# Local heads' attention woven with half-width projections and the index search, indexed heads behind

## Chip, core and metric

One core of a Trainium2 chip. The time is device microseconds of one execution; three executions of the kernel before took 2336.25, 2338.60 and 2347.31 us (median 2338.6).

## What is computed

One layer of an encoder over 1024 tokens of width 1024, all in float32. The change lies in its mixer, which the reference gives as (cut):

```python
proj = h @ W_in          # columns: a_q a_k a_v (512 each), i_q (512), i_k (64), i_w (8), b_q b_k b_v (512 each)
# rope on a_q, a_k, i_q, i_k, b_q, b_k
# group A, 8 heads of 64, indexed:
rel   = relu(einsum('bthd,bsd->bths', q_idx, k_idx))
score = einsum('bth,bths->bts', w_idx * w_scale, rel)       # inadmissible keys: -inf
_, sel = top_k(score, 256)                                  # 256 keys for each query
out_a = softmax(q @ k_sel * scale) @ v_sel
# group B, 4 heads with two softmax maps of 64 and values of 128, local (no selection):
attn  = prob[0] - lam * prob[1]
out_b = rms_norm(attn @ v) * subln_g * (1 - lambda_init)
h = layer_norm(alpha * h + concat(out_a, out_b) @ W_o)
# then a router over 64 experts, a shared expert, routed experts, a second norm, a gated embedding
```

A query sees the keys of its own and of earlier chunks of 64. In row tile t (128 queries) a score or logits row so has n = 128(t+1) keys. Row tiles 0 and 1 have no more than 256 keys and need no search.

## The kernel before

Each engine has a program of its own, and semaphores tie them together; nothing is scheduled at run time but what they wait for. There are eight row tiles of 128 tokens (NT = 8). The mixer goes in three parts.

*Index queries and keys.* The first two groups of columns (qi, 512, and ki with the head weights, 72) are projected, rotated on VectorE and turned with the embedding norm beside it, up to 103 us.

*Search and projections* (list `mixed`). For row tiles t = 2 to 7 an "index" step makes the scores of eight heads: TensorE `logit` products of qiT and kiT, two heads at a time in the two halves `lg[0]` and `lg[1]`, relu on ScalarE into two buffers `rel` (L837), weighed and added on VectorE (L1407, L1409). VectorE then runs 32 rounds, each `max` (L1415) and `match_replace` (L1416), which mark the 256 largest, and one operation turns the marks into an additive mask (L1417). Between the index steps TensorE makes the 48 products of the six other groups of columns (va, vb, qa, ka, kb, qb, each 512 wide, `project`, L985: eight products of 128 rows, each as two passes), 4, 6, 8, 9 and 11 behind the first five index steps and the rest behind the sixth. Their results lie in turn in the banks `pa[0]` and `pa[1]`; ScalarE copies them out (L785), GpSimd rotates q and k (L644 to L647), TensorE turns them (`turn_rot`, L961), ScalarE copies the turned blocks (L755). The weights of a group come in one load of 2 MB into one of two slots `w_sl`.

*Attention* (list `order`). 64 tasks: in each row tile four of the indexed group (two heads each) and four of the local group (two maps of one head), alternating A, B, A, B. A task is: logits (L1041; for B also L1047, L1049 for the last chunk), read on VectorE (`read_a`, L1641: mask added, maximum; `read_b`, L1651: maximum), two exponentials on ScalarE (L851), for B a combination of the two maps on VectorE (`combine`, L1659 to L1662), transposes of the probabilities in groups of four blocks (`turn_group`), a copy by ScalarE, and the product with the values (L1064) two groups later, into `pa[0]` for A and `pa[1]` for B. Turned blocks lie in a ring of RING = 4. On each engine the parts stand in the order of the list; the turns of a task come behind the logits of the next one. Row tile t - 1 is finished inside row tile t: sums over both groups, the norm of the local heads, eight turns of `mix`, the output projection (L1162, 32 passes), residual and layer norm on VectorE (L1673, L1318, L1700) with a power on GpSimd (L625), turns of the rows, the router (L1174). SP stores the rows and loads the next `h_in`, and fills 4 MB of `y_slots` for each row tile.

Behind the last task the shared expert runs with the routing, from 1020 us, and then the routed experts.

Of the kernel before, what the change touches and what calls it, by code (L numbers as in the profile page):

```python
# [19 lines left out]
ALU = mybir.AluOpType  # L20
# [38 lines left out]
RING = 4  # L59
# [3 lines left out]
GROUPS = [("qi", C_QI, 512), ("ki", C_KI, 72), ("va", C_VA, 512), ("vb", C_VB, 512),  # L63
          ("qa", C_QA, 512), ("ka", C_KA, 512), ("kb", C_KB, 512), ("qb", C_QB, 512)]
# [4 lines left out]
def build(nc, x, p, positions, ln_emb_g, ln_emb_b, w_in, w_o, lq1, lk1, lq2, lk2, subln_g, ln1_g, ln1_b,  # L69
# [23 lines left out]
    with ctx:  # L93
# [20 lines left out]
        w_sl = [at(8192, KC, 512), at(12288, KC, 512)]  # L114
        raw = [at(16384, 512), at(16896, 512)]
# [3 lines left out]
        qiT = qbT = at(20992, 4, S)  # L119
        kiT = at(25088, S)  # L120
        qaT, kaT, kbT = at(26112, 4, S), at(30208, 4, S), at(34304, 4, S)
# [7 lines left out]
        prob = [at(8192 + 1024 * i, 1024) for i in range(4)]  # L129
        pT = [at(12288 + 512 * i, 4, P) for i in range(RING)]  # L130
        mix = at(14336, D)
        mixT = at(15360, KC, P)
        h_in = at(16384, D)
        h1 = at(17408, D)
        g1, b1 = at(18432, D), at(19456, D)
        sq = at(20480, BH, P)
        wr = at(25088, KC, NE)
        rl = at(25600, NT, NE)
# [43 lines left out]
        w_shu, w_shd = at(26112, UW, name="shared_up"), at(30720, DW, name="shared_dn")  # L182
# [106 lines left out]
        mix_rdy = sem("mix_ready")  # L289
# [85 lines left out]
        TASKS = [(t, k % 2, k // 2) for t in range(NT) for k in range(2 * BH)]  # L375
        NTK = len(TASKS)
        LAST_A, LAST_B = 2 * BH - 2, 2 * BH - 1
# [6 lines left out]
        GROUPS_T = [(i, g) for i in range(NTK) for g in range((len(pieces(i)) + 3) // 4)]  # L384
        gid_of = {ig: n for n, ig in enumerate(GROUPS_T)}

# [3 lines left out]
        def after_values(i):  # L390

            return gid_of[i, n_groups(i) - 1] + 1

        def task(t, k):
            return t * 2 * BH + k

        MIX_AT, ROWS_AT = 5, 7
        order = []
        for i, (t, b, c) in enumerate(TASKS):
            k = 2 * c + b  # L400
            order.append(("logits", i))
            if t and k == MIX_AT:
                order.append(("mix", t - 1))
            if t and k == ROWS_AT:
                order.append(("rows", t - 1))
            for g in range(n_groups(i - 1) if i else 0):
                if g == n_groups(i - 1) - 1:
                    if t and k == MIX_AT:
                        order.append(("out", t - 1))
                    if t and k == ROWS_AT:  # L410
                        order.append(("router", t - 1))
                order.append(("group", gid_of[i - 1, g]))
        order += [("group", gid_of[NTK - 1, g]) for g in range(n_groups(NTK - 1))]
        order += [("values", len(GROUPS_T) - 2), ("values", len(GROUPS_T) - 1), ("turn", 0), ("shared", 0)]
        order += [("mix", NT - 1), ("out", NT - 1), ("shared", 1), ("rows", NT - 1), ("router", NT - 1)]
        order += [("shared", b) for b in range(2, SHB)]
        N_IDX = 6 * 8
# [10 lines left out]

        free_after, out_after, owner = {}, {}, [("relu", N_IDX - 1)] * 2 + [("relu", N_IDX)] * 2
        for what, i in order:  # L430
            if what == "logits":
                for j in range(2):
                    free_after[i, j] = [owner[q] for q in bank_numbers(i, j)]
                for j in range(2):
                    for q in bank_numbers(i, j):
                        owner[q] = ("exp", 2 * i + j + 1) if TASKS[i][1] else ("read", i + j + 1)
            if what == "out":
                both = (2, 3) if i == NT - 1 else (0, 1)
                out_after[i] = [owner[q] for q in both]
                for q in both:  # L440
                    owner[q] = ("out", i + 1)
        N_RC = 12
        T_LN = 2 * NT
        T_PROJ = NT * len(ROPED)

        def rows_turned(t):

            return 2 * (t + 1) + 2 * max(0, t - 2)

        def rot_turned(r):  # L450

            return (2 * min(r // 2 + 3, NT) if r < 2 * NT else T_LN) + r + 1

        def product_of(g, t):

            return 2 * t + g if g < 2 else g * NT + t

        def rotated_of(g, t):
            return 2 * t + g if g < 2 else ROPED.index(g) * NT + t


        BETWEEN = (4, 6, 8, 9, 11)
        rest = [(g, t) for g in range(2, NGR) for t in range(NT)]
        mixed = []
        for t in range(2, NT):
            mixed.append(("index", t, None))
            m = BETWEEN[t - 2] if t < NT - 1 else len(rest)
            mixed += [("project", g, t_) for g, t_ in rest[:m]]
            rest = rest[m:]
        assert not rest and sum(BETWEEN) <= 5 * NT  # L470

        turned_at, u = {}, T_LN + T_PROJ
        for what, i in order:
            if what == "group":
                u += 1
                turned_at["group", i] = u
            if what == "mix":
                u += 2
                turned_at["mix", i] = u
            if what == "rows":  # L480
                u += 2
                turned_at["rows", i] = u
# [7 lines left out]
        T_ALL = u  # L490

        @block.sync
        def _(sp):
# [17 lines left out]
            for g, (_, c0, n) in enumerate(GROUPS[1:], 1):  # L511
                if g >= 2:
                    sp.wait_ge(pj_rdy, NT * max(g - 1, 2))
                sp.dma_start(w_sl[g % 2][:, :, 0:n], w_in_k[:, :, c0:c0 + n]).then_inc(w_in_s[g % 2], 16)
# [8 lines left out]
            sp.wait_ge(t_out, T_LN + T_PROJ)  # L523
# [15 lines left out]
            sp.wait_ge(l_rdy, N_IDX + 2 * (NTK - 1))  # L539
# [73 lines left out]
        def _(pool):  # L613
# [17 lines left out]
            n_rot = 2 * NT  # L631
            for g in ROPED[2:]:
                for t in range(NT):
                    u = (ROPED.index(g)) * NT + t
                    src, dst = raw[u % 2].rearrange("p (h j c) -> p h j c", j=2, c=HALF), rot[u % 2].rearrange("p (h j c) -> p h j c", j=2, c=HALF)
                    tmp = rot2.rearrange("p (h j c) -> p h j c", j=2, c=HALF)
                    pool.wait_ge(pj_out, g * NT + t + 1)
                    pool.wait_ge(t_rdy, T_LN + u - 1)
                    pool.wait_ge(rot_rdy, u)
                    if u == n_rot:  # L640
                        pool.wait_ge(rope_rdy, 2)
                    cb = cosd[:, t, :].rearrange("p (j c) -> p j c", j=2).unsqueeze(1).broadcast_to([P, 8, 2, HALF])
                    sb_ = sind[:, t, :].rearrange("p (j c) -> p j c", j=2).unsqueeze(1).broadcast_to([P, 8, 2, HALF])
                    pool.tensor_tensor(dst, src, cb, ALU.mult).then_inc(rope_own2, 1)  # L644
                    pool.tensor_tensor(tmp, src[:, :, ::-1, :], sb_, ALU.mult).then_inc(rope_own2, 1)
                    pool.wait_ge(rope_own2, 2 * (u - n_rot + 1))
                    pool.tensor_tensor(dst, dst, tmp, ALU.add).then_inc(rot_rdy, 1)  # L647
            for t in range(NT):
                rsqrt(t + 1, (ms, sq_rdy), rms, rms_rdy)
                rsqrt(NT + t + 1, (vareps[:, 0, :], var_rdy), rs[:, 0, :], rstd_rdy)  # L650
# [95 lines left out]
        def _(act):  # L746
# [25 lines left out]
            def copy_out(g, t):  # L772
                name, c0, n = GROUPS[g]
                u = product_of(g, t)
                act.wait_ge(pj_rdy, u + 1)
                if name[0] == "v":
                    dst = (va if name == "va" else vb)[:, t, :]
                else:
                    r = rotated_of(g, t)
# [3 lines left out]
                if name == "va" and t == 0:  # L783
                    act.wait_ge(h_st, 16 * NT)
                act.activation(dst, pa[u % 2][:, 0:n], ACT.Copy).then_inc(pj_out, 1)  # L785

            def turned(g, t):
                name, ts = GROUPS[g][0], slice(t * P, (t + 1) * P)
                turn_out(kiT[:, ts] if name == "ki" else dstT[name][:, :, ts])
# [39 lines left out]
            last = None  # L829
            for what, a, t in mixed:  # L830
                if what == "index":
                    n = P * (a + 1)
                    for u in range(8 * (a - 2), 8 * (a - 1)):
                        act.wait_ge(l_rdy, u + 1)
                        if u >= 2:
                            act.wait_ge(rel_used, u - 1)
                        act.activation(rel[u % 2][:, 0:n], lg[u % 2][:, 0:n], ACT.Relu).then_inc(l_act, 1)  # L837
# [961 lines left out]
```

## Time and profile before

| | |
|---|---|
| profiled execution | 2343.56 us (span 2341.9) |
| TensorE busy | 2108.9 us, 90% |
| VectorE busy | 1619.3 us, 69% |
| ScalarE, GpSimd busy | 931.7, 396.7 us |
| index queries and keys | 0 to 103.0 us |
| search and projections | to 545.3 |
| attention, to the end of the seventh output product | to 983.9 |
| to the first turn of the shared stage | to 1020.1 |
| shared and routed experts, end | 1321.8 us more |

A busy share is a mean over all stages; the granted clock is TensorE's share of full speed, and 0.50 is 1.2 GHz, 1.00 is 2.4 GHz. The window of an engine's row gives start and length in us; what stands in brackets is the time that the engine was idle before it, and who released it.

### The profile page before, as it was taken

The numbers are of one execution on the slowest core, as the hardware profiler recorded it, in microseconds if no ns is written. First come the engines' busy times: TensorE is split into PE (matmuls) and PEld (weight loads), VectorE is DVE, ScalarE is ACT, GpSimd is POOL, SyncE is SP. The second block draws the span as 40 slices with busy tenths as digits, with TensorE's granted clock in tenths as the row PEclk, the third lists the DMA queues.
The fourth block names the chain that finished last, engine by engine and source line by source line (L and its number), as shares of the span: only waits on it lengthen the run. The fifth ranks groups of instructions, "written<-read, shape, count | busy, mean of one in ns | idle before, by whom it ended". The sixth has DMA issues, their size and how long they took to land.

```text
span 2341.9 us, 30877 instructions
## 1 busy us (share of the span) xinstructions
PE 2108.9 (90%) x9070; PEld 1451.0 (62%) x9071; DVE 1619.3 (69%) x2606; ACT 931.7 (40%) x1441; POOL 396.7 (17%) x421
## 2 busy tenths in 40 slices
PE   7978998896889999978899999999999999994997
PEld 4533444344666777744477778888888777783443
DVE  7588999796444555524667786767666777877995
ACT  2211112212233444411157675666555666661111
POOL 0000144341000000000011111111111111113662
PEclk9988999996788999988889999999999999997999
DMA  4201110004222222054269897878776998978772
GB/s 179 99 0 36 36 36 14 23 0 175 90 90 90 91 90 91 8 189 155 90 221 353 311 340 261 313 276 293 293 256 237 326 346 290 344 266 313 262 272 86
DMA packets 92382, 423.92 MB, mean 181 GB/s; under 512 B 17424, under 2 KB 18576, under 8 KB 66832
## 3 DMA queue, kind: packets, MB, share of 16 engines
q1 hardware_dynamic: 53856, 301.24, 35.3%
q0 software_dynamic: 23472, 67.14, 8.9%
q10 hardware_dynamic: 14976, 54.53, 5.7%
q8 instruction: 45, 0.74, 0.1%
q14 instruction: 33, 0.27, 0.0%
HBM read 374.10 MB, written 100.66 MB: 203 GB/s over the span
## 4 chain that ended last, share of the span: by engine, by line
PE 66%; DVE 20%; DMA 6%; issue 4%; ACT 3%; POOL 1%; POOLq 0%; SPq 0%; ACTq 0%; DVEq 0%
PE logit L1214 20%; PE logit L1226 10%; PE acc L985 9%; DVE at L1416 5%; PE logit L1162 5%; DVE at L1415 5%; PE turn L961 4%; PE acc L1064 4%; PE turn L1111 3%; DVE acc L1766 3%; PE logit L1041 3%; PE logit L1080 2%; DMA raw_up<-in_w_exp_up 2%; DMA y_slots<-at 2%; PE logit L1016 1%
## 5 line engine op out<-in xcount | busy, mean ns | idle before, releaser
L985 PE MATMUL acc<-at,at 128*128 128x512 f32 (+1 forms) x1024 | 411.8, 558 | 0.0
L1572 DVE TENSOR_TENSOR lo_up<-raw_up,hi_up 128x1024 fp32r<-128x1024 f32 x256 | 296.5, 1220 | 103.3 <-ACT hi_up L804 103.3
L985 PEld LDWEIGHTS acc<-at,at 128*128 128x128 f32 x1024 | 184.1, 192 | 203.3 <-issue 203.3
L804 ACT ACTIVATE hi_up<-raw_up 128x1024 fp32r<-128x1024 f32 x256 | 249.9, 1048 | 54.4 <-DMA raw_up<-in_w_exp_up 27.4
L755 ACT ACTIVATE at<-turn 128x512 f32<-128x512 f32 (+4 forms) x232 | 122.3, 534 | 282.7 <-PE turn L961 263.1
L1214 PE MATMUL logit<-hi_up,xT_hi 128*128 128x512 f32 x768 | 204.4, 409 | 25.2 <-issue 24.3
L1214 PE MATMUL logit<-hi_up,xT_lo 128*128 128x512 f32 x768 | 195.3, 396 | 0.0
L1214 PE MATMUL logit<-lo_up,xT_hi 128*128 128x512 f32 x768 | 191.0, 391 | 0.0
L961 PE MATMUL turn<-at,at 128*128 128x128 f32 x792 | 137.4, 301 | 56.5 <-DVE at L1323 17.5
L679 POOL COPY at<-idx_all 128x1 uint32 (+1 forms) x99 | 46.2, 467 | 832.4 <-PE turn L1111 721.2
L785 ACT ACTIVATE at<-acc 128x512 f32<-128x512 f32 x64 | 35.3, 551 | 355.8 <-PE acc L985 355.8
L1415 DVE MAX8 at<-at 128x8 f32<-128x384 f32 (+5 forms) x192 | 171.9, 895 | 6.6
L1214 PEld LDWEIGHTS logit<-hi_up,xT_hi 128*128 128x128 f32 x768 | 139.4, 191 | 56.9 <-issue 30.5
L1416 DVE MATCH_REPLACE8 at<-at,at 128x384 f32<-128x384 f32 (+5 forms) x192 | 168.2, 876 | 0.0
L961 PEld LDWEIGHTS turn<-at,at 128*128 128x128 f32 x792 | 100.7, 156 | 105.0 <-issue 52.6
L1214 PEld LDWEIGHTS logit<-hi_up,xT_lo 128*128 128x128 f32 x768 | 144.3, 188 | 33.5
L1214 PEld LDWEIGHTS logit<-lo_up,xT_hi 128*128 128x128 f32 x768 | 145.0, 189 | 31.7
L900 ACT ACTIVATE at<-logit 128x1024 f32<-128x1024 f32 x97 | 99.6, 1027 | 158.9 <-DMA y_slots<-at 108.4
L1546 DVE TENSOR_TENSOR at<-at,logit 128x256 f32<-128x256 f32 x104 | 43.3, 417 | 155.3 <-ACT at L793 155.1
L1572 DVE TENSOR_TENSOR lo_dn<-raw_dn,hi_dn 128x1024 fp32r<-128x1024 f32 x128 | 150.4, 1216 | 0.3
L1562 DVE TENSOR_TENSOR xT_lo<-turn,xT_hi 128x512 fp32r<-128x512 f32 x194 | 124.6, 683 | 10.1 <-ACT xT_hi L810 10.1
L804 ACT ACTIVATE hi_dn<-raw_dn 128x1024 fp32r<-128x1024 f32 x128 | 128.6, 1060 | 3.1 <-DMA raw_dn<-in_w_exp_down 3.1
(223 smaller groups left out, 3414.4 us busy)
## 6 DMA issues: line engine op xcount, KB each, us to landing
raw_up<-in_w_exp_gate SPq DMA_DIRECT2D x64, 1024.0 KB, 8.8
raw_up<-in_w_exp_up SPq DMA_DIRECT2D x64, 1024.0 KB, 10.9
raw_dn<-in_w_exp_down SPq DMA_DIRECT2D x64, 1024.0 KB, 7.9
y_slots<-at ACTq DMA_DIRECT2D x104, 512.0 KB
at<-in_w_in SPq DMA_DIRECT2D x7, 2048.0 KB, 7.8
at<-in_x SPq DMA_DIRECT2D x8, 512.0 KB, 8.0
h_emb<-at SPq DMA_DIRECT2D x8, 512.0 KB, 2.6
at<-in_w_o SPq DMA_DIRECT2D x1, 4096.0 KB, 12.9
```

The lines of the kernel that those rows point to most:

```text
L755: act.activation(dst, src, ACT.Copy).then_inc(t_out, 1)
L804: act.activation(hi[:, h], raw_w[:, h], ACT.Copy).then_inc(hi_rdy, 1)
L900: act.activation(y_sb, lg[1][:, :], ACT.Copy).then_inc(y_out, 1)
L961: m = pe.transpose(tp[tu[0] % 2][0:s_.shape[1], j * P:j * P + P], s_, idn)
L985: m = pe.matmul(pa[u % 2][:, 0:n], hT[:, k, t * P:(t + 1) * P], w_sl[g % 2][:, k, 0:n], start=(k == 0), stop=(k == KC - 1))
L1162: m = pe.matmul(out_bank(i)[:, c * 512:(c + 1) * 512], mixT[:, k, :], wo[:, k, c * 512:(c + 1) * 512], start=(k == 0), stop=(k == KC - 1))
L1214: m = pe.matmul(lg[0][:, 0:2 * ED].rearrange("p (j f) -> p j f", j=2), x_[:, k, :], up_v(w[j])[:, :, k, :], start=(c == 0), stop=(c == 3 * ...
L1226: m = pe.matmul(lg[1][:, c * 512:(c + 1) * 512], h_[:, j, :], dn_v(w[place])[:, j, c * 512:(c + 1) * 512], start=(i == 0), stop=(i == 5))
L1415: link(dve.max(m8, score[t]))
L1416: link(dve.match_replace(score[t], m8, score[t], TAKEN))
L1562: dve.tensor_tensor(xTl[:, 4 * b:4 * b + 4, :], tp[b].rearrange("p (a b) -> p a b", b=P), xTh[:, 4 * b:4 * b + 4, :], ALU.subtract).then_i ...
L1572: dve.tensor_tensor(lo[:, h], raw_w[:, h], hi[:, h], ALU.subtract).then_inc(done, 1)
```

## The change

The two lists become one, `order`, with entries for each engine.

- The groups of columns come as qi, ki, vb, kb, qb (512 wide), and then va, ka, qa in two halves of 256 columns each: 24 wide products and 48 half ones. The half ones use the one bank `pa[0]` (TensorE waits for the copy of the product just before), and each half has its own load of 1 MB into `w_hf`.
- The first section holds the index steps 2, 3, 4 and 5 with 6, 7, 8 and 3 wide products behind them. Of row tile 5's 32 rounds, 10 stand here.
- The woven stage holds the 32 local tasks. Each has one round of the search between its reads and its combination and one or two behind it (22 rounds over tasks 0 to 7, index step 6 and 32 rounds over tasks 8 to 19, index step 7 and 32 rounds over 20 to 31), one half product, and a second one if its number is odd. The local rows are summed, normed and scaled here and kept in place of the queries (`qbT`).
- The indexed stage holds the 32 indexed tasks, and in it the output projections of row tiles 0 to 6 and the rows and routers of 0 to 5, those one row tile later than before.
- Buffers move; RING is 3; `mix` holds the indexed half only; the probabilities of indexed tasks alternate between two pairs of buffers.

```diff
-RING = 4
+RING = 3
-GROUPS = [("qi", C_QI, 512), ("ki", C_KI, 72), ("va", C_VA, 512), ("vb", C_VB, 512),
-          ("qa", C_QA, 512), ("ka", C_KA, 512), ("kb", C_KB, 512), ("qb", C_QB, 512)]
+GROUPS = [("qi", C_QI, 512), ("ki", C_KI, 72), ("vb", C_VB, 512), ("kb", C_KB, 512), ("qb", C_QB, 512),
+          ("va", C_VA, 256), ("va", C_VA + 256, 256), ("ka", C_KA, 256), ("ka", C_KA + 256, 256),
+          ("qa", C_QA, 256), ("qa", C_QA + 256, 256)]
+FIRST_HALF = 5
...
-        TASKS = [(t, k % 2, k // 2) for t in range(NT) for k in range(2 * BH)]
+        TASKS = [(t, 1, c) for t in range(NT) for c in range(BH)] + [(t, 0, c) for t in range(NT) for c in range(AH // 2)]
...
+        products = [(g, t) for g in range(2, FIRST_HALF) for t in range(NT)]
+        for a, rounds, n in ((2, 32, 6), (3, 32, 7), (4, 32, 8), (5, 10, 3)):
+            order += [("index", a), ("rounds", rounds)]
+            add_products(n)
+        order.append(("turn_rot", *last.pop()))
+        products = [(g, t) for g in range(FIRST_HALF, NGR) for t in range(NT)]
+        left = 22
+        for s in range(NB):
+            if s in (8, 20):
+                order.append(("index", 6 if s == 8 else 7))
+                left = 32
+            t, c = s // BH, s % BH
+            behind = {8: 8, 20: 20, NB: NB}[min(q for q in (8, 20, NB) if q > s)] - s
+            now = (left + behind - 1) // behind
+            left -= now
+            order.append(("logits", s))
+            order += [("rounds", 1), ("exp", s, 0)]
+            if s % 2:
+                add_products(1)
+            order += [("values", n) for n in (groups_of(s - 1) if s else [])]
+            if t and c == 0:
+                order.append(("b_sums", t - 1))
+            order.append(("exp", s, 1))
+            add_products(1)
+            order.append(("combine", s))
+            if t and c == 0:
+                order.append(("b_norm", t - 1))
+            if t and c == 1:
+                order.append(("b_scale", t - 1))
+            order.append(("rounds", now - 1))
+            order += [("group", n) for n in groups_of(s)]
...
+        for i in range(NB, NTK):
+            t, _, c = TASKS[i]
             order.append(("logits", i))
+            due = [("exp", i, 0), ("exp", i, 1)]
+            if t and c == 1:
+                add_values()
+                order.append(("a_sums", t - 1))
+            if t and c == 2:
+                order.append(("mix", t - 1))
+            if t and c == 3:
+                order.append(("scale", t - 1))
+            if t > 1 and c == 0:
+                order.append(("rows", t - 2))
...
             def project(g, t):
...
-                    pe.wait_ge(pj_out, u - 1)
+                    pe.wait_ge(pj_out, u - 1 if g < FIRST_HALF else u)
...
                 if what == "mix":
-                    pe.wait_ge(mix_rdy, i + 1)
-                    for b in range(2):
-                        turn([mix[:, (4 * b + j) * P:(4 * b + j + 1) * P] for j in range(4)], ident)
+                    pe.wait_ge(suma_read, i + 1)
+                    pe.wait_ge(bs_rdy, i + 1)
+                    turn([mix[:, j * P:(j + 1) * P] for j in range(4)], ident)
+                    turn([qbT[:, j, i * P:(i + 1) * P] for j in range(4)], ident)
...
             def logits(i):
...
+                if i == 0:
+                    pe.wait_ge(t_out, B_TURNED)
+                if i == NB:
+                    pe.wait_ge(t_out, A_TURNED)
```

## Rows read from the trace of the kernel before

**Rows 1.** The page, part 2: granted clock of TensorE in 40 slices, in tenths.

```profile
PEclk9988999996788999988889999999999999997999
```

**Rows 2.** Stretches (us): busy time of each engine with instructions, then clock, DMA share, GB/s.

```profile
103.00:545.30 442.30, 392.31 (x1058) 175.99 (x1058) 397.55 (x634) 80.04 (x131) 120.61 (x96) 0.94 0.09 32
545.30:597.75 52.45, 38.36 (x180) 30.94 (x180) 29.84 (x108) 17.04 (x67) 1.03 (x1) 0.50 0.44 163
597.75:656.13 58.38, 51.26 (x228) 35.79 (x229) 24.03 (x69) 16.61 (x48) 1.57 (x2) 0.75 0.26 90
...
899.70:970.09 70.39, 68.41 (x433) 53.00 (x432) 37.57 (x69) 32.71 (x63) 1.56 (x2) 0.98 0.22 75
...
983.90:1020.10 36.20, 21.48 (x174) 18.88 (x172) 17.68 (x30) 10.91 (x20) 1.56 (x2) 0.85 0.68 248
...
103.00:216.00 113.00, 87.17 (x208) 36.32 (x208) 98.97 (x223) 17.93 (x33) 0.00 (x0) 0.84 0.15 54
```

**Rows 3.** VectorE in time: start, length, line, operation, shapes, [idle before, releaser]. Search and first read.

```profile
283.48 0.62 DVE L1407 TENSOR_SCALAR at<-at,at 128x768 f32<-128x768 f32 x1
...
294.12 0.96 DVE L1415 MAX8 at<-at 128x8 f32<-128x768 f32 x1
...
296.17 0.96 DVE L1415 MAX8 at<-at 128x8 f32<-128x768 f32 x1
...
453.39 1.58 DVE L1407 TENSOR_SCALAR at<-at,at 128x1024 f32<-128x1024 f32 x1 [5.19 <-ACT at L837]
...
470.48 1.23 DVE L1415 MAX8 at<-at 128x8 f32<-128x1024 f32 x1
...
473.06 1.23 DVE L1415 MAX8 at<-at 128x8 f32<-128x1024 f32 x1
...
553.94 0.29 DVE L1641 CUSTOM_DVE_ANT_0 at<-logit,at 128x128 f32<-128x128 f32 x1
```

**Rows 4.** TensorE in time: projections, and the first local logits.

```profile
38.76 1.90 PE L985 MATMUL acc<-at,at 128*128 128x72 f32 x16
...
298.23 7.03 PE L985 MATMUL acc<-at,at 128*128 128x512 f32 x16
305.10 0.60 PE L961 MATMUL turn<-at,at 128*128 128x128 f32 x4
...
543.95 0.66 PE L961 MATMUL turn<-at,at 128*128 128x128 f32 x4 [4.16 <-POOL at L647]
...
546.76 1.11 PE L1049 MATMUL logit<-at,at 1*128 1x64 f32 x4
```

**Rows 5.** TensorE in time: attention, an output product, and the first turn of the shared stage.

```profile
621.73 1.97 PE L961 MATMUL turn<-at,at 128*128 128x128 f32 x8 [3.25 <-DVE at L1700]
...
957.43 1.99 PE L1041 MATMUL logit<-at,at 64*128 64x512 f32 x8
959.35 0.66 PE L961 MATMUL turn<-at,at 128*128 128x128 f32 x4
...
962.06 1.95 PE L1041 MATMUL logit<-at,at 64*128 64x512 f32 x8
...
964.69 1.09 PE L961 MATMUL turn<-at,at 128*128 128x128 f32 x8
...
970.09 13.95 PE L1162 MATMUL logit<-at,at 128*128 128x512 f32 x32
...
1020.09 1.97 PE L961 MATMUL turn<-at,rows 128*128 128x128 f32 x8 [13.57 <-DMA rows<-h_mix]
```

**Rows 6.** VectorE's groups by shape, 103 to 1007: busy us, mean ns, idle before.

```profile
L1651 DVE TENSOR_REDUCE at<-logit 128x1 f32<-128x1024 f32 x8 | 9.7, 1218 | 4.7 <-PE logit L1049 4.7
...
L1662 DVE SCALAR_TENSOR_TENSOR at<-at,at,at 128x1024 f32<-128x1024 f32 x4 | 5.1, 1284 | 0.1
...
L1651 DVE TENSOR_REDUCE at<-logit 128x1 f32<-128x128 f32 x8 | 2.3, 289 | 5.2 <-PE logit L1049 5.2
...
L1662 DVE SCALAR_TENSOR_TENSOR at<-at,at,at 128x128 f32<-128x128 f32 x4 | 1.4, 352 | 0.1
```

More of the change, by code:

```diff
@@ L413, in build @@
[L413 to L417, printed above, removed]
+        GROUPS_T = [(i, g) for i in range(NTK) for g in range(n_groups(i))]
+        gid_of = {ig: n for n, ig in enumerate(GROUPS_T)}
@@ L419, in out_bank @@
+        for n in groups_of(NTK - 1):
+            add_group(n)
+        add_values()
+        order += [("a_sums", NT - 1), ("rows", NT - 2), ("router", NT - 2), ("turn", 0), ("shared", 0)]
+        order += [("mix", NT - 1), ("out", NT - 1), ("mixed", NT - 1), ("scale", NT - 1), ("shared", 1)]
+        order += [("rows", NT - 1), ("router", NT - 1)] + [("shared", b) for b in range(2, SHB)]
         def out_bank(t):
@@ L458, in rotated_of @@
[L458 to L470, printed above, removed]
@@ L476, in build @@
                 turned_at["group", i] = u
-            if what == "mix":
+            if what in ("mix", "rows"):
                 u += 2
[L479 to L482, printed above, removed]
+                turned_at[what, i] = u
             if what == "router":
@@ L653, in _ @@
+            for what, i, *more in order:
+                if what == "project" and i in ROPED:
+                    rope(i, more[0])
+                if what == "b_norm":
+                    rsqrt(i + 1, (ms, sq_rdy), rms, rms_rdy)
+                if what == "mixed":
+                    rsqrt(NT + i + 1, (vareps[:, 0, :], var_rdy), rs[:, 0, :], rstd_rdy)
             pool.wait_ge(h1_rdy, NT)
@@ L852, in exponential @@
                                accum_out=ssum[t % 2][:, col:col + 1]).then_inc(e_rdy, 1)
-            due = []
-            for what, i in order:
-                if what == "logits":
-                    while due:
-                        exponential(*due.pop(0))
-                    due = [(i, 0), (i, 1)]
+            for what, i, *more in order:
+                if what == "index":
+                    relu(i)
+                if what == "project":
+                    copy_out(i, more[0])
+                if what == "turn_rot":
+                    turned(i, more[0])
+                if what == "exp":
+                    exponential(i, more[0])
                 if what == "group":
@@ L1140, in _ @@
             assert T_ALL % 2 == 0
-            for what, i in order:
+            for what, i, *more in order:
+                if what == "index":
+                    index_scores(i)
+                if what == "project":
+                    project(i, more[0])
+                if what == "turn_rot":
+                    turn_rot(i, more[0])
                 if what == "logits":
```

408 lines of the change are left out of this document (218 added, 190 removed).

## Prediction

> **What bounds the kernel now.** I read the page first, then the stretches, then two engines in order of time. The page gives TensorE 90% busy, VectorE 69%, and a granted clock that dips to 0.6 and 0.7 in slices 10 and 11 (526 to 643 us), and else only once near the end [rows 1]. The stretches show why [rows 2]. Index search and projections last 442.3 us (103.0 to 545.3) with TensorE busy 392 and VectorE 398: the two are nearly level. The first row tiles of attention are poor: 52.5 us at a granted clock of 0.50 (the 1.2 GHz level) with TensorE busy 38, then 58.4 us at 0.75; the row tiles near the end run at 0.97 to 1.00 with 2 us idle in 70. From 1020 us on nothing is touched, 1321.8 us.
>
> VectorE works through the search block by block, block 5 from 283.48, block 7 from 453.39, and is through when the first attention logits are read, at 553.94 [rows 3]. So before, VectorE is the pacer to 554, and then TensorE, with its stalls, to the end of the seventh output projection at 983.9.
>
> **What TensorE's part costs at full clock, and so the stalls.** A 512-wide product is 16 passes in 6.87 us (298.23 to 305.10), 0.43 each [rows 4]. In the last row tile an indexed pair of heads takes 1.92 for logits (957.43 to 959.35), and two groups of turn and values follow in 2.71, so 1.33 to 1.36 each [rows 5]. Of its groups it has four. A local head pair takes 2.63 (962.06 to 964.69) and has two groups. With m = t+1 blocks of keys I fit logits 0.2 + 0.215m (indexed), 0.85 + 0.215m (local), and 0.333 a turned block, 2m or m of them. Up to 983.9 the indexed tasks then hold 119 us (31 logits, 279 of 288 blocks), the local ones 103, seven output products of 13.8 [rows 5] 97 and 3 more for the first at low clock, their turns, rows and routers 29 to 32. That is 351 of 438.5 us, so some 88 us are stalls and low clock. The same sum for 899.7 to 970.1 gives 66.8 of 70.4, and for 597.75 to 656.13 it gives 38 of 58: the stalls lie in the early row tiles.
>
> **The change, part by part.**
>
> *First section.* 24 wide products stand between the index blocks 2 to 5, and only 10 of block 5's rounds. Six products (before four) behind block 2 end at about 155 and seven behind block 3 at about 217, as VectorE arrives. Before, a first pair of scores lay ready; now it is made late, about 3.5 us for each of blocks 3 and 4. Block 5 so starts at 283.5 + 7 and takes 10.6 to weigh (283.48 to 294.12) and 10 rounds of 2.05 (294.12 to 296.17) [rows 3]: VectorE is through at 322. Then logits of local tasks wait for the last rotation: before, TensorE sat 4.16 us there, and from that turn to the end of the first local logits (543.95 to 547.87) 3.9 us went, at low clock [rows 4]. Local tasks are read from 330.
>
> *Woven stage, VectorE.* Rounds: 22 of 2.05, 32 of 2.32 (between the neighbours), 32 of 2.58 (470.48 to 473.06) [rows 3]: 202. Weighing blocks 6 and 7, eight heads at about the combination's length each, 9.2 + 10.6; final marks 3. 32 local tasks: two reductions at their duration + 0.10, then a combination at duration + 0.37; 0.289 and 0.352 in the first row tile, 1.218 and 1.284 in the last [rows 6]: 1.5 to 4.4, 95 in sum. Sums, norm and scale 4.0 for each of seven row tiles: 28. Together 348 us.
>
> *Woven stage, TensorE.* A half product is 16 passes of 256 columns. No row has them; a 72-wide product takes 1.90 us for 16, at most 0.12 a pass [rows 4], and a 512-wide one 0.43, so a pass costs between 0.12 and 0.43. I take the streaming share, 0.214, since the load of the weights fits into 0.12 already: 3.43 a product, 165 for 48. At 0.12 it would be 92, and 330 if a half product cost as much as a full one. With tasks 108, rotated blocks 10, scores of two index blocks 16: 299. So VectorE, 348, sets the pace, and 49 us of TensorE stay idle.
>
> *Its stalls.* A step runs: reductions, one round, combination, one or two rounds. With two rounds behind the combination (22 of the 32 tasks), TensorE turns the block and has the next logits 3.7 us later in row tile 7, the rounds last 5.2: covered. Odd tasks put two products on TensorE, 12.4 us with the rest in row tile 6 (6.9 products, 1.5 values, 0.6 a rotated turn, 0.8 turns, 2.4 logits, small waits), against 12 on VectorE: the even step's lead pays the difference. With one round (s = 6, 7, 16 to 19, 28 to 31) the next logits are late by 0.3 to 1.9 each, about 10 in sum. ScalarE's second exponential queues behind the copy of the first product of an odd task, which costs only where VectorE has no lead: inside these 10. The relus and pairs of index blocks 6 and 7 cost 8 (before, 5.19 ahead of block 7 and more between its heads: 17 us from 453.39 to 470.48, of which the eight heads are 10.6 [rows 3]). I add 6 for low clock behind TensorE's pauses: 24. Their bounds are 0 and twice as much, 48. Indexed tasks are then read from 330 + 348 + 24 = 702, against 554 before.
>
> The edits costed at nothing: one bank for half products instead of two (its wait is for ScalarE's copy, a whole step earlier, or behind the values); RING 3 for 4 (values follow turns by two groups); rotation on GpSimd (under 4 us for a wide tile, with a step of 8 us or more over it); the other place of the local rows (same shapes, same eight turns). SP issues six loads of 1 MB for three of 2 MB, under steps of 10 us, and the output weights only behind the last product, some 30 us before the first output product; if they came late, that product and all behind it would. The eight fills follow each row tile as before; a row tile lasts over 20 us, so they don't meet.
>
> *Indexed stage.* 119 + 97 + 3 + 32 = 251 at full clock to the end of the seventh output product. Stalls: none of the combination's waits are left, but row tile 0 is a chain (4), row tile 1 is at low clock (8), the turned rows still wait for the layer norm (before 3.25 us at 621.73 [rows 5]), which I put at 4, 3, 2, 2, 1, 0 with as much again for the clock behind the first ones (21), and small waits for banks and copies 7: 40, against 88 before. Twenty would be the rate of the late row tiles; 70 most of what is there now. End: 702 + 251 + 40 = 993, against 983.9: +9.
>
> *Behind it.* Before, TensorE waits for rows, until 1020.1, behind the last fill and the shared weights [rows 2, 5]. All three are released 9 to 12 us after the seventh output product in both orders, so this distance (36.2 us) stays, though TensorE has less to do in it; the rest (1321.8) stays.
>
> The sum is against the profiled execution, 2343.6 us (span 2341.9 and 1.7 around it): 2352.6. The shown median, 2338.6, is 5 below it, so I forecast 2348. A difference of 0.5% (11.7 us) is about what a measurement tells from none.
>
> **A rule against the change.** In this trace the clock is at the lower level for about a third of the time (mean 0.84) from 103 to 216, where TensorE is busy 87 of 113 us [rows 2]; the woven stage has 299 of 372 and a pause of 2 to 3 us in most even steps. The Trainium skill, "TensorE: Matmul & The Clock Gate", section on HAM oscillation, says that pauses between bursts drop the array to half rate again and again, and that work should be arranged without them. By that rule the woven stage would fall to the low level in every step; by the late row tiles, where pauses of under 1 us left the clock at 0.98, it needn't. What it would make is the second rival.
>
> **Rivals.**
>
> *Faster: TensorE stays warm, waits hidden.* Woven stage with 12 us of stalls, indexed stage with 25: 330 + 348 + 12 + 251 + 25 = 966, or -18 against 983.9: 2321. For it: VectorE's spare rounds stand behind each combination. Against it: the layer norm's wait stays. Chance 0.21.
>
> *Slower: low clock in the odd steps.* A step with two half products at 1.2 GHz takes 6.9 us more on TensorE; VectorE's lead hides some 2, so 4.5 or so each. Six of the 16 odd steps give +27: 2375. One is enough to pass the 0.5% bound from my forecast. For it: [rows 2] at 103 to 216. Against it: a slow TensorE has no pauses left, and goes back. Chance 0.17.
>
> *Slower: the indexed stage keeps today's stalls* (70 or more of 88, since low row tiles are short chains whatever runs beside them): +30, 2378. It decides from 42 us of stalls on. Chance 0.10.
>
> **The numbers.** The forecast's case has chance 0.52 and its own range 2335 to 2358; 0.06 of it is faster by over 0.5%, 0.36 within, 0.10 slower. With the rivals: faster 0.27, within 0.36, slower 0.37. The range goes to 2318 and 2376, where about a tenth lies outside on either side.
>
> **What would show it.** In the changed profile: VectorE begins local tasks near 330 and indexed ones near 702; VectorE is over 90% busy between; a half product takes 3.4 us; the seventh output product ends near 993; 36 us later the shared stage starts. Wrong if half products take more than 4 us, if the granted clock in the woven stage is under 0.85, or if row tiles 2 to 4 of the indexed stage lose more than 8 us each.

## The result and the profile after

The changed kernel takes 2364.6 us (median of 6 runs, 2361.2 to 2369.4), the kernel before 2342.9 in the runs beside it (6 runs, 2336.3 to 2349.1): ratio 1.0091, interval [1.0071, 1.0110]. It is slower by 0.9%, 21.7 us. I had forecast 9 more (2348 against 2338.6), with chance 0.36 for a change within 0.5% and 0.37 for slower than that. The 2364.6 lie outside the forecast case's own range (2335 to 2358) and inside the wide one (2318 to 2376). The profiled execution took 2366.8 us (span 2365.1).

First the same kind of stretches as in [rows 2]: first section, woven stage, indexed stage by its parts, and the stretch up to the shared stage.

```profile
103.00:328.30 225.30, 202.27 (x557) 92.41 (x556) 189.78 (x367) 43.24 (x76) 60.81 (x48) 0.95 0.11 37
328.30:723.80 395.50, 339.64 (x1755) 268.37 (x1755) 339.23 (x553) 114.32 (x272) 79.64 (x103) 0.91 0.05 15
745.46:788.72 43.26, 38.42 (x142) 25.18 (x143) 11.87 (x34) 10.28 (x28) 0.55 (x1) 0.72 0.35 123
788.72:827.52 38.80, 35.11 (x157) 22.75 (x156) 12.86 (x34) 11.60 (x31) 0.56 (x1) 0.87 0.38 136
...
949.70:996.29 46.59, 44.86 (x273) 31.29 (x272) 17.32 (x34) 19.36 (x39) 0.55 (x1) 1.00 0.32 114
...
103.00:1010.10 907.10, 807.67 (x3670) 539.80 (x3670) 627.07 (x1173) 255.93 (x575) 144.75 (x158) 0.92 0.17 60
1010.10:1046.30 36.20, 18.50 (x158) 16.76 (x156) 9.61 (x16) 8.71 (x16) 0.54 (x1) 0.81 0.68 248
```

The reader is to see two things. From 103 to the end of the seventh output product 907.1 us go, and the same work took 880.9 before, with this row:

```profile
103.00:983.90 880.90, 794.34 (x3269) 472.45 (x3270) 613.67 (x1158) 247.78 (x530) 131.01 (x109) 0.91 0.17 62
```

Of the 26 us, TensorE is busy for 13 (808 against 794) and idle for 13 (99 against 87). And in the woven stage neither engine is full: TensorE and VectorE are each busy 340 of 395.5 us, 86%. The forecast had VectorE at 348 of 372.

VectorE in time, at the starts and ends of the stages (columns as in [rows 3]; L1747 is `read_b`, L1491 the weighing, L1755 the combination, L1737 `read_a`):

```profile
328.29 0.29 DVE L1747 TENSOR_REDUCE at<-logit 128x1 f32<-128x128 f32 x1 [5.76 <-PE logit L1122]
...
396.84 0.69 DVE L1491 TENSOR_SCALAR at<-at,at 128x896 f32<-128x896 f32 x1 [2.72 <-ACT at L924]
397.63 1.15 DVE L1493 SCALAR_TENSOR_TENSOR at<-at,at,at 128x896 f32<-128x896 f32 x1
401.89 2.41 DVE L1493 SCALAR_TENSOR_TENSOR at<-at,at,at 128x896 f32<-128x896 f32 x2 [3.11 <-ACT at L924]
405.54 2.40 DVE L1493 SCALAR_TENSOR_TENSOR at<-at,at,at 128x896 f32<-128x896 f32 x2 [1.24 <-ACT at L924]
409.18 1.15 DVE L1493 SCALAR_TENSOR_TENSOR at<-at,at,at 128x896 f32<-128x896 f32 x1 [1.24 <-ACT at L924]
...
492.73 0.16 DVE L1755 RECIPROCAL at<-at 128x1 f32<-128x1 f32 x1 [2.39 <-ACT prob_b L931]
...
519.42 0.16 DVE L1755 RECIPROCAL at<-at 128x1 f32<-128x1 f32 x1 [4.47 <-ACT prob_b L931]
...
612.74 0.16 DVE L1755 RECIPROCAL at<-at 128x1 f32<-128x1 f32 x1 [3.02 <-ACT prob_b L931]
...
723.76 0.29 DVE L1737 CUSTOM_DVE_ANT_0 at<-logit,at 128x128 f32<-128x128 f32 x1 [3.34 <-PE logit L1114]
```

The local tasks begin at 328.3, the indexed ones at 723.8. In the changed kernel and the variants of it below, whose edits cannot act before the first local read, that read comes between 327.0 and 330.7, so a difference of under 4 us between two such stamps says nothing by itself. What VectorE waits for between them, added up (the waiting line and who released it: us in total, times, longest):

```profile
DVE at L1755 <- ACT prob_b L931: 15.5, 9, 4.5
DVE at L1747 <- PE logit L1122: 13.3, 9, 5.8
DVE at L1493 <- ACT at L924: 12.5, 6, 3.3
DVE at L1491 <- ACT at L924: 5.2, 2, 2.7
DVE at L1737 <- PE logit L1114: 3.3, 1, 3.3
```

The 5.8 of the second line is the wait that ends at 328.29, before the stage. The other waits add up to 44: exponentials 15.5, next logits 7.5, the chains of the two index blocks 17.7 (in the rows at 396.84 to 409.18 they are 8.3 for block 6), the first indexed logits 3.3.

TensorE in time (columns as in [rows 4]): half products, turned rows that wait for the layer norm, the first turn of the shared stage.

```profile
335.65 3.72 PE L1063 MATMUL acc<-w_half,at 128*128 128x256 f32 x16
339.21 0.38 PE L1140 MATMUL acc<-at,turned 128*128 128x128 f32 x2
...
485.19 6.08 PE L1063 MATMUL acc<-w_half,at 128*128 128x256 f32 x16
...
511.07 6.78 PE L1063 MATMUL acc<-w_half,at 128*128 128x256 f32 x16
...
605.31 5.75 PE L1063 MATMUL acc<-w_half,at 128*128 128x256 f32 x16
...
768.77 1.97 PE L1039 MATMUL turn<-at,h 128*128 128x128 f32 x8 [4.02 <-DVE h L1798]
...
810.31 1.49 PE L1039 MATMUL turn<-at,h 128*128 128x128 f32 x8 [3.07 <-DVE h L1798]
...
1046.27 1.97 PE L1039 MATMUL turn<-at,rows 128*128 128x128 f32 x8 [16.92 <-DMA rows<-h_mix]
```

A half product takes 3.56 us (335.65 to 339.21), twice that is 7.1 against 6.87 for a wide one [rows 4]. 48 of them against 24 wide ones make 6 of the 13 us in which TensorE is busy longer. Seven of the 48 run wholly or in part at the low clock and take 5.4 to 6.8 us (at 328.54, 367.04, 420.45, 485.19, 511.07, 568.35 and 605.31), 15 us more than seven others. Three of them stand just ahead of VectorE's three longest waits for exponentials (2.39, 4.47 and 3.02 us, 9.9 of the 15.5).

### The profile page after: what moved, and what is told of

It reads as the page before. It is cut to its first block, busy times and chain, and to the rows that moved or that the text cites. A ratio compares the mean times of both kernels' runs of the same rounds, so it can differ in the third digit from the quotient of the medians.

```text
span 2365.1 us, 31818 instructions
## 1 busy us (share of the span) xinstructions
PE 2121.2 (90%) x9454; PEld 1516.6 (64%) x9455; DVE 1624.2 (69%) x2606; ACT 938.0 (40%) x1481; POOL 409.7 (17%) x469
## 4 chain that ended last, share of the span: by engine, by line
PE 67%; DVE 18%; DMA 7%; issue 4%; ACT 3%; SPq 1%; POOL 1%; POOLq 0%; ACTq 0%; DVEq 0%
PE logit L1296 19%; PE acc L1063 13%; PE logit L1308 9%; PE logit L1244 5%; PE turn L1039 3%; PE turn L1188 3%; DVE acc L1856 3%; PE acc L1140 3%; DVE at L1506 3%; DVE at L1505 2%; DMA y_slots<-at 2%; PE logit L1114 2%; PE logit L1157 2%; DMA raw_up<-in_w_exp_up 2%; PE logit L1092 2%
## 5 line engine op out<-in xcount | busy, mean ns | idle before, releaser
L1063 PE MATMUL acc<-at,at 128*128 128x512 f32 (+1 forms) x640 | 243.1, 535 | 0.2 <-DMA at<-in_w_in 0.2
L1063 PE MATMUL acc<-w_half,at 128*128 128x256 f32 x768 | 191.5, 406 | 2.0 <-ACT at L872 1.9
L765 POOL COPY at<-idx_all 128x1 uint32 (+1 forms) x99 | 46.6, 471 | 829.2 <-PE turn L1188 717.7
L1063 PEld LDWEIGHTS acc<-at,at 128*128 128x128 f32 x640 | 111.9, 193 | 117.3 <-issue 116.3
L1063 PEld LDWEIGHTS acc<-w_half,at 128*128 128x128 f32 x768 | 153.1, 205 | 26.4 <-ACT at L872 2.3
L872 ACT ACTIVATE at<-acc 128x256 f32<-128x256 f32 (+1 forms) x88 | 39.3, 446 | 306.3 <-PE acc L1063 306.3
L841 ACT ACTIVATE turned<-turn 128x512 f32<-128x512 f32 (+3 forms) x128 | 66.1, 527 | 194.9 <-PE turn L1039 194.0
L1653 DVE TENSOR_TENSOR xT_lo<-turn,xT_hi 128x512 fp32r<-128x512 f32 x194 | 124.5, 682 | 10.6 <-ACT xT_hi L898 10.6
```

The costliest lines, as they stand in the source:

```text
L1063: m = pe.matmul(product_bank(g, t), hT[:, k, t * P:(t + 1) * P], weights(g)[:, k, 0:n], start=(k == 0), stop=(k == KC - 1))
L1653: dve.tensor_tensor(xTl[:, 4 * b:4 * b + 4, :], tp[b].rearrange("p (a b) -> p a b", b=P), xTh[:, 4 * b:4 * b + 4, :], ALU.subtract).then_i ...
```

## The experiments

The totals alone mislead for two of the kernels: where the data changes, so does the number of routed blocks that are gathered behind the mixer: 99 before, after and in all kernels that compute the same, 100 without block 7's rounds and 98 with the half products cut. A block is worth some 10 us. So I also compare two stamps of each profile: the first indexed read on VectorE (723.8 in the changed kernel) and the first turn of the shared stage (1046.3). The distance between them is 322.5.

**Both exponentials first.** In odd tasks ScalarE makes the second exponential ahead of the copy of the first half product.

```diff
-            order += [("rounds", 1), ("exp", s, 0)]
+            order += [("rounds", 1), ("exp", s, 0), ("exp", s, 1)]
...
-            order.append(("exp", s, 1))
             add_products(1)
```

> The changed kernel, in odd tasks both exponentials ahead of the copy of the first half product on ScalarE. In the changed kernel VectorE waited 15.5 us for exponentials ahead of nine combinations of the woven stage (4.47 at most), of 56 us that it was idle there. If ScalarE's order holds up VectorE, the pacer: these waits go, and the time is 10 to 15 us less, about 2352. If VectorE's waits only follow TensorE's low clock (a product of 6.8 us where others take 3.6), the wait moves to the next logits and the time stays within 4 us of 2365.

Measured: 2362.2 us, ratio to the kernel before 1.0089 [1.0057, 1.0122]; first indexed read at 722.2, 1.6 earlier (3.4 counted from the first local read of each). VectorE's waits in the woven stage, the three largest:

```profile
DVE at L1746 <- PE logit L1121: 17.7, 13, 5.8
DVE at L1492 <- ACT at L923: 13.0, 6, 2.8
DVE at L1490 <- ACT at L923: 10.1, 2, 6.6
```

The waits for exponentials (15.5) are gone, and nearly nothing is won: the logits' waits grew from 13.3 to 17.7 and the index chains' from 17.7 to 23.1. So the order of ScalarE's queue was not what cost the time: the wait moved to the next logits and relus.

**Block 7's rounds behind the output products.** Block 6's 32 rounds are spread over tasks 8 to 31, and block 7's 32 go ahead of the residuals of the first six output products.

```diff
-                left = 32
+                if s == 8:
+                    assert left == 0
+                    left = 32
...
-            behind = {8: 8, 20: 20, NB: NB}[min(q for q in (8, 20, NB) if q > s)] - s
+            behind = (8 if s < 8 else NB) - s
...
             if t and c == 2:
+                order.append(("rounds", {1: 6, 2: 6, 3: 5, 4: 5, 5: 5, 6: 5}.get(t, 0)))
                 order.append(("mixed", t - 1))
```

> The changed kernel, with block 6's 32 rounds spread over tasks 8 to 31 and block 7's 32 rounds (83 us of VectorE) moved out of the woven stage into the waits of VectorE for output products 0 to 5 of the indexed stage (six or five rounds each, just ahead of the residual; these waits sum to 112 us over seven). If VectorE paces the woven stage (339 busy of 395.5 us): the stage falls to TensorE's own work, about 325 to 335 us, the indexed stage stays at 286 to 300, and the time is 50 to 65 us less, about 2305. If TensorE with its low clock paces it (340 busy of 395.5, granted clock 0.91): the stage falls by no more than 20 us and the time is 2345 or more.

Measured: 2329.2 us, ratio 0.9948 [0.9925, 0.9971]. First indexed read at 687.2 (36.6 earlier), first turn of the shared stage at 1009.6: between them 322.4, as in the changed kernel. 77 us of VectorE work (262.5 busy in the woven stage for 339.2) cost nothing behind the outputs, where VectorE in the changed kernel waits 112 us for output products, in seven waits:

```profile
DVE h L1769 <- PE logit L1244: 112.3, 7, 17.4
```

In front they were worth half of their length, 36.6 us where I had expected 50 to 65. TensorE then sets most of the pace: it is busy 318 of 358.9 us at a granted clock of 0.97, and VectorE waits 51.5 us, 19 times, for logits (5.8 of them ahead of the stage).

```profile
328.30:687.20 358.90, 318.04 (x1765) 255.64 (x1766) 262.53 (x456) 115.06 (x272) 79.63 (x103) 0.97 0.05 15
DVE at L1749 <- PE logit L1124: 51.5, 19, 5.8
```

**The same rounds left out.** The kernel leaves out block 7's selection, so the indexed heads of the last row tile attend by the raw scores, not by the chosen keys.

```diff
-                left = 32
+                if s == 8:
+                    assert left == 0
+                    left = 32
...
-            behind = {8: 8, 20: 20, NB: NB}[min(q for q in (8, 20, NB) if q > s)] - s
+            behind = (8 if s < 8 else NB) - s
```

> As the run before, but block 7's rounds are left out altogether (the last row tile's indexed heads so attend by the raw scores, not by the chosen keys). The difference to the run before is what 83 us of rounds cost behind the output products: 0 to 5 us if they hide there, 80 if VectorE had no room. Against the changed kernel 50 to 65 us less if VectorE paces the woven stage, under 20 if TensorE does.

Measured: 2341.1 us, ratio 0.9990 [0.9971, 1.0010], with one routed block more. First indexed read at 689.0, shared stage at 1012.5: both 2 to 3 us behind the kernel that makes the rounds. Leaving them out wins nothing, so they are hidden there, within the 4 us by which such stamps differ.

**Half products with 8 of their 16 passes.**

```diff
-                for k in range(KC):
+                kc = KC if g < FIRST_HALF else KC // 2
+                for k in range(kc):
...
-                                  start=(k == 0), stop=(k == KC - 1))
+                                  start=(k == 0), stop=(k == kc - 1))
```

> The changed kernel with each half product of the woven stage cut to half its passes (8 of 16; its values are so sums over half the columns). TensorE loses 48 x 1.78 = 85 us of work there. If VectorE paces the stage and waits only here and there for TensorE, the time falls by 10 to 30 us (the waits for exponentials and logits, 23 us). If TensorE and its low clock pace it, by 60 or more.

Measured: 2348.8 us, ratio 1.0015 [0.9995, 1.0034], with one routed block fewer. 48 times 1.78 = 85 us of TensorE's work are gone, and the first indexed read comes at 715.4, only 8.4 earlier (the shared stage, at 1033.9, 12.4). The stretch, TensorE's longest wait and VectorE's waits in it:

```profile
328.30:715.30 387.00, 285.05 (x1379) 213.49 (x1378) 340.02 (x552) 113.10 (x272) 82.09 (x103) 0.79 0.05 15
```

```profile
PE turn L1039 <- DVE prob_b L1759: 81.5, 25, 6.9
...
DVE at L1748 <- PE logit L1123: 16.4, 8, 5.8
DVE at L1494 <- ACT at L924: 15.0, 6, 3.2
DVE at L1756 <- ACT prob_b L931: 5.1, 5, 2.0
DVE at L1492 <- ACT at L924: 2.3, 2, 1.2
```

So a tenth of the work removed comes back as time: in the changed kernel it is not TensorE's work but VectorE's program, 352 us long without its waits, that sets most of the woven stage. VectorE still waits some 34 us in it. The waits for exponentials fell from 15.5 to 5.1 and the chains' stayed (17.3 for 17.7), while those for logits within the stage went from 7.5 to 10.6, with the granted clock down from 0.91 to 0.79. What this clock cost, the run does not separate from what the shorter products gave.

**Index pairs apart.** The four pairs of heads of block 6 are scored and weighed inside tasks 0, 2, 4 and 6, those of block 7 inside 12, 14, 16 and 18, in place of one chain of four pairs in front of tasks 8 and 20. (The edit is shortened: `PLAN` stands for the table of these pairs, and the weighing and the scores now take one pair each.)

```diff
-                order.append(("index", 6 if s == 8 else 7))
...
+            if s in PLAN:
+                order.append(("scores", *PLAN[s]))
             order.append(("combine", s))
...
             order.append(("rounds", now - 1))
+            if s in PLAN:
+                order.append(("weigh", *PLAN[s]))
```

> The changed kernel, with the scores of blocks 6 and 7 no longer made in one go ahead of tasks 8 and 20, but pair by pair inside even tasks (0, 2, 4, 6 and 12, 14, 16, 18): the pair behind the task's half product, its weighing behind the task's last round. In the changed kernel VectorE waited 17.7 us for relus at these two places and TensorE 11.9 us, at a granted clock of 0.75 for block 7. If these chains are what I sized too small, the indexed stage starts 12 to 18 us earlier (706 to 712 instead of 723.8), time about 2350. If the waits only move, as with the exponentials, less than 5 us.

Measured: 2346.5 us, ratio 1.0014 [1.0001, 1.0027]: 18 us of the 21.7 are gone. First indexed read at 700.7 (23.1 earlier), shared stage at 1023.1 (also 23.1 earlier). The stretch, and VectorE's waits in it:

```profile
328.30:700.70 372.40, 324.15 (x1759) 257.77 (x1758) 339.24 (x552) 113.36 (x272) 79.91 (x103) 0.95 0.05 16
```

```profile
DVE at L1752 <- PE logit L1125: 11.6, 6, 5.8
DVE at L1760 <- ACT prob_b L934: 9.2, 7, 3.6
DVE at L1494 <- issue: 1.2, 1, 1.2
```

VectorE does the same work (339.2 us). The chains' 17.7 us of waits have gone, and of the exponentials' 15.5 another 6. My reading of the second part, which no run tests by itself: while VectorE stood in a chain, TensorE worked only for that chain, and the products of the steps behind it came later.

**Both edits together.**

> Both: block 7's rounds behind the output products, and the pairs of blocks 6 and 7 apart. In the kernel with the rounds moved alone the indexed stage starts at 687.2, and TensorE, busy 318 of 358.9 us, waits 11.9 us in these chains and holds up VectorE 51.5 us ahead of reads. If TensorE paces this version, the chains' 11.9 us and some of VectorE's go from its path: start at 670 to 677, time 10 to 17 us less than 2329. If VectorE still did, the same; if the exchange of three engines in each task does, under 5 us.

Measured: 2319.7 us (2302.2 to 2321.2), ratio 0.9900 [0.9881, 0.9919]. Stamps 668.3 and 993.2, 55.5 and 53.0 earlier than in the changed kernel; the two edits alone make 36.6 + 23.1 = 59.7. The stamps come from an execution of 2309.6 us, 10 below the median; by the medians the two edits together are worth 44.9, and alone 35.4 + 18.1 = 53.5. I had expected the first indexed read at 670 to 677 and 10 to 17 us less than 2329.

**Rows and router one task later.** The turned rows and the router of row tile t-2 stand in the second task of row tile t, not the first.

```diff
-            if t > 1 and c == 0:
+            if t > 1 and c == 1:
                 order.append(("rows", t - 2))
```

> The changed kernel, with the turn of the rows and the router of row tile t - 2 one indexed task later (second task of row tile t instead of the first). TensorE waited 9.3 us for the layer norm there (six times, 4.0 at most), and its clock was 0.72 and 0.87 in the row tiles around the longest waits. If these waits and the low clock behind them are the indexed stage's stalls, the stage (286.3 us from its first read to the end of the seventh output product) falls by 9 to 15. If the short chains of row tiles 0 and 1 are, by under 4.

Measured: 2349.6 us, ratio 1.0022 [1.0004, 1.0041]. First indexed read at 724.5 (as in the changed kernel), shared stage at 1031.0, 15.3 earlier. In the changed kernel TensorE waits 4.0 us at 768.77 and 3.1 at 810.31 for the layer norm of the row tile before; here it waits for neither. The stage from the first indexed read to the end of the seventh output product falls from 286.4 to 270.4 us, where I had expected 9 to 15 less. From one output product to the next now go 36.5 and 32.0 us for the first two pairs, against 43.3 and 38.8: 13.6 for 7.1 us of waits. I put the rest down to the clock and what stood behind: from 745.5 to 827.5 the granted clock was 0.79, here 0.90 in the corresponding stretch.

**The kernel before, with block 7's rounds behind its output products.** The same plan of rounds, in the old order (cut).

```diff
+                if t == NT - 1:
+                    continue
                 for _ in range(NKEEP // 8):
...
                     if t and k == MIX_AT:
+                        last_rounds(t)
                         mixed_rows(t - 1)
```

> The kernel before (no weaving), with block 7's 32 rounds taken from the end of the search and put ahead of the residuals of row tiles 0 to 5. If VectorE's rounds were all that kept attention waiting (it was through at 553.94), but TensorE's projections end at 545.3 anyway: attention starts 8 us earlier and the time falls by 6 to 9 us. If the rounds paced the whole section, by 30 or more, which would mean that the weaving attacked the right thing in the wrong place. If the rounds don't hide behind the output products, it gets slower.

Measured: 2346.2 us, ratio 1.0011 [0.9998, 1.0023], where I had expected 6 to 9 us less. VectorE is through with its part of the search 76.9 us earlier, and the first attention logits are read 3 us earlier than the 553.94 of [rows 3]:

```profile
550.83 0.29 DVE L1650 CUSTOM_DVE_ANT_0 at<-logit,at 128x128 f32<-128x128 f32 x1 [76.88 <-PE logit L1041]
```

In the old order the last rounds were hidden already, beside the products behind block 7. My reading "VectorE is the pacer to 554" was wrong there: its last 77 us beside that stage's end cost nothing, and the products behind block 7 set the time from 474 on (TensorE is busy 72 of the 76.9 us).

In the old order the rounds are not free behind the output products, either: from the first read to the first turn of the shared stage go 476.8 us, against 466.2. TensorE now waits for the residuals, with which VectorE frees the bank of the next logits; the row of this run, and the one of the kernel before:

```profile
PE logit L1041 <- DVE at L1682: 14.3, 6, 4.6
...
PE logit L1041 <- DVE at L1673: 1.1, 3, 0.4
```

**All three edits on the changed kernel.**

> Three edits at once: block 7's rounds behind the first six output products (block 6's spread over tasks 8 to 31), the pairs of index blocks 6 and 7 inside even tasks, and the rows and router of row tile t-2 at the second task of a row tile. My theory: the first two shorten the woven stage (in profiles 36.6 and 23.1 us at the first indexed read), the third the indexed stage (about 15 us between that read and the shared stage), so they lie in different stages and add up except where the rounds, now behind the outputs, fill the room that the later rows would have given: first indexed read 670 us or earlier, shared stage's first rotation at 975 to 985 us, total 2300 to 2312 us, ratio to the kernel before .982 to .987. The rival: the rounds and the later rows compete for VectorE behind the output products, and the third edit gives nothing on top: shared stage at 993, total about 2320 us, as with the first two alone.

Measured: 2297.2 us (5 runs, 2292.9 to 2298.8), ratio to the kernel before 0.9792 [0.9774, 0.9810]: 2.1% faster than before, 67 us faster than the changed kernel, and 3 us below the range that I had given. First indexed read at 674.2, shared stage at 973.3.

```profile
328.30:674.20 345.90, 319.08 (x1765) 255.43 (x1766) 261.72 (x456) 114.69 (x273) 81.09 (x103) 0.97 0.05 16
674.20:937.40 263.20, 250.06 (x1362) 166.63 (x1363) 178.55 (x352) 98.77 (x227) 4.31 (x7) 0.97 0.43 155
...
103.00:937.40 834.40, 772.31 (x3673) 513.71 (x3672) 631.79 (x1178) 256.67 (x575) 146.18 (x158) 0.96 0.18 66
```

Between the two stamps lie 299.1 us, against 306.5 with the later rows alone and 322.5 in the changed kernel: the rounds don't compete with the later rows, as my rival had it. TensorE is busy 772 us where it was 808 (its work is the same, the clock 0.96 instead of 0.92) and idle 62 instead of 99. The first indexed read is 4 to 6 us later than I expected from the two edits: up to there this kernel has the same order as the one with both edits, yet it stands 3.7 us behind already at the first local read, 2.9 a few tasks on, and loses some 1.6 more at each of two places. I have not found the reason.

## Why the prediction was right or wrong, step by step

*First section, 330.* Measured 328.3. Right within what such stamps scatter.

*Half products, 3.43.* Measured 3.56 at full clock; 6 us in all, off the pacing engine.

*Woven stage, VectorE's work 348.* Measured 395.5 - 44 = 351.5. Right within 4 us, and the half passes of the fourth experiment show that TensorE's work did not set the stage. The sign "VectorE is over 90% busy between" did not come out: it was 86%.

*Woven stage, stalls 24: this is the step that failed.* Measured 44. With the work's 3.5 and the 1.7 of the first section the indexed read comes 22 late (723.8 for 702). The term most off is "the relus and pairs of index blocks 6 and 7 cost 8": they waited 17.7 us, and taking the chains apart gave 23.1. The row to size it was there. In [rows 3] block 7's chain takes 17 us for 10.6 of work, with 5.2 ahead of it: 11.6 for one block, where I put 8 for two. The waits for logits and exponentials were 23, where I had 10 and 6 for low clock. Moving ScalarE's work gave 1.6 to 3.4 of it, so its queue is not where they came from. And 3.3 us for the first indexed logits I had not counted: behind the last local task there is no round left to hide them.

*Indexed stage, 251 + 40.* Measured 286.4 from 723.8 to 1010.2, so 35 of stalls. In the last kernel TensorE is busy 250 us of this stage's 263 at a clock of 0.97, which bears the 251 out. One of its terms does not follow from the figures beside it: 31 logits and 279 blocks at 0.333 make 128, not 119. By then the changed kernel has turned 252 indexed blocks and multiplied 244 of them, and with these the term is 117 to 119; the sum holds, the count does not. The stalls lie where I had them: with my own terms (half of each row tile on either side of the product, 13.8 for the product and 4.3 for turns, rows and router) the intervals between output products should be 27.7, 31.2, 34.8, 38.3, 41.8 and 45.3, and they were 43.3, 38.8, 38.3, 40.0, 43.9 and 46.6. So the first loses 15.6, the second 7.6, the third 3.5. By the sign that I had set (more than 8 us each in row tiles 2 to 4) only the first of them, from the middle of row tile 1 to that of 2, is over it. That the turned rows would wait for the layer norm, with as much again for the clock behind it (21 in sum), is about the size of what the later rows gave back, 15.3.

*Behind it, 36.2.* Measured 36.2 (1010.1 to 1046.3). Right, with 3 us less in the rest (1318.8).

*Sum.* -1.7 + 3.5 + 20 at the indexed read, -5 in the indexed stage, -3 behind it: 14 above the profiled 2352.6. The 8 us of the last two terms hid a third of the miss, by luck: the indexed read alone was 22 late.

*The sign and the rivals.* I gave more than 0.5% slower 0.37, hardly more than within 0.5%. The mechanism was mostly the forecast's: VectorE as pacer, few stalls in the indexed stage. The rival of the low clock is there in part. The granted clock in the woven stage was 0.91, not below the 0.85 that I had set, but seven half products ran long, and three of them stand ahead of 9.9 us of waits; the rival had +27. No run holds the clock and changes nothing else, so its own share stays open. The rival of today's stalls (88, or 70) is not it: there were 35.

The Trainium skill, "TensorE: Matmul & The Clock Gate", section on HAM oscillation, says that pauses between bursts drop the array to half rate again and again. The trace agrees that it drops, at row tile 1 of the indexed stage above all, where 43.3 us ran at 0.72; but what it costs goes by who paces. At 0.79 in a stage that VectorE paces the stage was no longer, though with 85 us less of TensorE's work; in the indexed stage, where TensorE paces, two short waits of 7.1 us together were worth 13.6.

The Trainium skill, "Perfetto Trace Analysis", section on optimization strategy, advises to interleave stages whose most contended engines differ. Here that alone cost 0.9%: the local tasks went into a stage in which both engines were nearly full already (398 and 392 of 442 us [rows 2]), and VectorE was left idle in the stage behind it (98 busy of 286). With its rounds put into that stage and its chains taken apart it was 1.0% faster than before, and 2.1% with the rows later. Whether the old order would gain as much from the last two edits, no run shows; from the rounds alone it gained nothing.

What stays open: which share of the 23 us of waits for logits and exponentials comes from TensorE's low clock and which from products that stand ahead of the logits; whether the weaving is needed for the 2.1%; and why the profiled executions of one order differ by 4 to 6 us by the end of the woven stage.

## What to carry to other kernels

When two stages are woven, add up each engine's own program for the woven stage and for what is left behind it; if one engine paces the first and is idle in the second, move its deferrable work over before anything else (here 77 us of rounds, hidden in the woven order, not wholly in the old one). Count a chain across three engines (scores, relu, weighing) with its own stalls from a row of before, per block: the pacing engine has nothing else to do beside it until it is cut into pieces between other work. Test "engine X paces" by cutting X's work, and the other's: the busy shares of both were 86% here, and one cut of 85 us gave 8.4, the other, of 77 us, gave 36.6.

## What the hardware showed unexpectedly

A product 256 wide costs per pass 0.22 us and one 512 wide 0.43, so halving the width cost 4% only. TensorE's granted clock can be 0.79 over 387 us in a stage that is 8.4 us shorter than at 0.91, where VectorE paces and 85 us of TensorE's work are gone. And a kernel that computes other data can differ by some 10 us in stages that its edit does not touch (98, 99 or 100 routed blocks), which is why stamps were compared and not totals alone.
